# Expert keys: high and low parts of the prompt as one 512-column moving operand, with a second sum added by VectorE

## What was changed

The two separate tensors of the prompt's parts become one tensor with two halves. In the expert-keys stage, the new `key_tile` multiplies `w_hi` with both halves in one matmul of 512 columns, whose two results lie in the two halves of a whole PSUM bank; `w_lo` by the high part adds into the first half with 256 columns as before. ScalarE copies the second half to SBUF, ahead of its split of block 2k+5; VectorE adds the first half to it, which frees the bank; ScalarE applies the gelu in SBUF. Four semaphores of an earlier stage are joined into two (not shown).

```diff
@@ -173,8 +173,8 @@
         here = ExitStack()
         raw_more = sb("raw_more", [P, 4, BLK], scope=here)
         here.close()
-        xs_hi = sb("xs_hi", [P, KT, NT], F32R)
-        xs_lo = sb("xs_lo", [P, KT, NT], F32R)
+        xs = sb("xs", [P, 2, KT, NT], F32R)
+        xs_hi, xs_lo = xs[:, 0], xs[:, 1]
         ident = sb("ident", [P, P])
         iota = sb("iota", [P, P])
         iota16 = sb("iota16", [P, TOPK])
...
@@ -1048,15 +1047,18 @@
                 next_hi(U0 + 2 * k + 4)
                 if group_at(k) is not None:
                     gate_hot(group_at(k))
-                next_hi(U0 + 2 * k + 5)
                 slot = k // 2 % 2
                 if k % 2 == 0 and k >= 4:
                     act.wait_ge(act_stored[slot], 16 * (k // 4))
-                A(gelu_st[:, slot, k % 2, :], ps[:, k % 2, 0:NP], ACT.Gelu_apprx_tanh).then_inc(bank_free, 1)
+                act.wait_ge(w_released, U0 + 2 * k + 2)
+                act.copy(gelu_st[:, slot, k % 2, :], ps[:, k % 2, NP:2 * NP]).then_inc(half_copied, 1)
+                next_hi(U0 + 2 * k + 5)
+                act.wait_ge(bank_free, taken(U_T + k))
+                A(gelu_st[:, slot, k % 2, :], gelu_st[:, slot, k % 2, :], ACT.Gelu_apprx_tanh).then_inc(gelu_done, 1)
                 if group_at(k - 1) is not None:
                     keep_group(group_at(k - 1))
                 if k % 2:
-                    act.wait_ge(bank_free, taken(U_T + k))
+                    act.wait_ge(gelu_done, k + 1)
                     act.dma_start(act_d[k // 2], gelu_st[:, slot].rearrange("p i n -> p (i n)")
                                   ).then_inc(act_stored[slot], 16)
                 if k == DOT_U + DOT_TILES + 2:
...
@@ -1591,9 +1593,18 @@
                    ).then_inc(xs_lo_done, 1)
             ahead, dotted = 4, 0
 
+            def add_halves(k):
+
+                half = gelu_st[:, k // 2 % 2, k % 2, :]
+                dve.wait_ge(half_copied, k + 1)
+                TT(half, ps[:, k % 2, 0:NP], half, ALU.add).then_inc(bank_free, 1)
+
             def next_lo():
 
                 nonlocal ahead
+                k = (WQ0 + ahead - U0 - 5) // 2
+                if WQ0 + ahead == U0 + 2 * k + 5 and k >= 0:
+                    add_halves(k)
                 split_lo(Place(WQ0 + ahead))
                 ahead += 1
 
...
@@ -1766,9 +1777,9 @@
                 next_lo()
                 if group_at(k) is not None:
                     set_hot(group_at(k))
+                next_lo()
                 if k >= P - 2:
                     make_lo(k - P + 2)
-                next_lo()
                 for j in due(k, DOT_U, DOT_TILES, 0, SLOTS):
                     dot()
             assert dotted == SLOTS
...
@@ -2306,8 +2317,25 @@
                                      hot[:, m % 2, 1, t, :], start=True, stop=True)
                 last.then_inc(hot_used, 1)
 
+            def key_tile(k):
+
+                out = ps[:, k % 2, :].rearrange("p (a n) -> p a n", a=2)
+                pe.wait_ge(bank_free, U_T + k + 1)
+                for half in range(2):
+                    n = U0 + 2 * k + half
+                    split_done(Place(n))
+                    for j in range(8):
+                        w, kt = slice(j * P, (j + 1) * P), 8 * half + j
+                        if kt < KT - 1:
+                            pe.matmul(out, w_hi[:, n % 4, w], xs[:, :, kt, 0:NP], start=kt == 0, stop=False)
+                        last = pe.matmul(ps[:, k % 2, 0:NP], w_lo[:, n % 4, w], xs_hi[:, kt, 0:NP], start=False,
+                                         stop=False)
+                        if kt == KT - 1:
+                            last = pe.matmul(out, w_hi[:, n % 4, w], xs[:, :, kt, 0:NP], start=False, stop=True)
+                    last.then_inc(w_released, 1)
+
             for k in range(P):
-                project(Place(U0 + 2 * k), Place(U_T + k), k % 2, xs_hi, xs_lo, NP)
+                key_tile(k)
                 if k == 2:
                     score(2)
                 if k == 14:
```

More of the change, by code:

```diff
@@ L367, in build @@
         v_done, s_out, s_back, s_kept = sem("v_done"), sem("s_out"), sem("s_back"), sem("s_kept")
-        cc_hi_done, cc_lo_done = sem("cc_hi_done"), sem("cc_lo_done")
-        osw_hi_done, osw_lo_done = sem("osw_hi_done"), sem("osw_lo_done")
+        branch_hi_done, branch_lo_done = sem("branch_hi_done"), sem("branch_lo_done")
         gl_loaded, o_taken = [sem("gl_loaded0"), sem("gl_loaded1")], sem("o_taken")
@@ L377, in build @@
             sem("t_scored"), sem("t_read"), sem("t_picked"), sem("t_exped"), sem("r_done"))
-        idx_set, row_used = sem("idx_set"), sem("row_used")
+        idx_set, row_used, gelu_done, half_copied = sem("idx_set"), sem("row_used"), sem("gelu_done"), sem("half_copied")
         row_loaded = [sem(f"row_loaded{i}") for i in range(ROWS)]
@@ L659, in _ @@
                 pool.wait_ge(s, 16 * (3 * KT // 2))
-            pool.wait_ge(osw_lo_done, 1)
+            pool.wait_ge(branch_lo_done, 3)
             pool.dma_start(acc[:], a["xT"]).then_inc(acc_loaded, 16)
@@ L954, in _ @@
                     act.wait_ge(km_used, 2 * NB)
-                    A(cc_hi[:, 0:4, :], cc[:, 0:4, :], ACT.Copy).then_inc(cc_hi_done, 1)
+                    A(cc_hi[:, 0:4, :], cc[:, 0:4, :], ACT.Copy).then_inc(branch_hi_done, 1)
                 if s == SLOT_N - 2:
                     act.wait_ge(v_done, NB)
-                    A(cc_hi[:, 4:8, :], cc[:, 4:8, :], ACT.Copy).then_inc(cc_hi_done, 1)
+                    A(cc_hi[:, 4:8, :], cc[:, 4:8, :], ACT.Copy).then_inc(branch_hi_done, 1)
             act.wait_ge(w_released, OPROJ0)
@@ L965, in _ @@
             act.wait_ge(s_kept, 2)
-            A(osw_hi[:], hb[:, 8:8 + HG, :], ACT.Copy).then_inc(osw_hi_done, 1)
+            A(osw_hi[:], hb[:, 8:8 + HG, :], ACT.Copy).then_inc(branch_hi_done, 1)
             with act.Fori(0, 2) as i:
@@ L1485, in _ @@
                     part = slice(4 * c, 4 * c + 4)
-                    dve.wait_ge(cc_hi_done, c + 1)
+                    dve.wait_ge(branch_hi_done, c + 1)
                     dve.wait_ge(v_done, NB)
                     TT(cc_lo[:, part, :], cc[:, part, :], cc_hi[:, part, :].bitcast(F32), ALU.subtract
-                       ).then_inc(cc_lo_done, 1)
+                       ).then_inc(branch_lo_done, 1)
                 if s < 2 * HG and s % 2 == 0:
@@ L1532, in _ @@
                    ).then_inc(xs_lo_done, 1)
-            dve.wait_ge(osw_hi_done, 1)
-            TT(osw_lo[:], hb[:, 8:8 + HG, :], osw_hi[:].bitcast(F32), ALU.subtract).then_inc(osw_lo_done, 1)
+            dve.wait_ge(branch_hi_done, 3)
+            TT(osw_lo[:], hb[:, 8:8 + HG, :], osw_hi[:].bitcast(F32), ALU.subtract).then_inc(branch_lo_done, 1)
             with dve.Fori(0, 2) as i:
@@ L2175, in _ @@
                     memory_turn(s - M_SLOT)
-            pe.wait_ge(cc_lo_done, 2)
+            pe.wait_ge(branch_lo_done, 2)
             pe.wait_ge(n_kept, 2)
@@ L2186, in _ @@
                         if u:
-                            pe.wait_ge(osw_lo_done, 1)
+                            pe.wait_ge(branch_lo_done, 3)
                             split_done(n + 2)
```

## The computation

```python
gate = jax.nn.softmax(sv, axis=-1)
act = jax.nn.gelu(jnp.einsum('td,thkd->thk', xb, wu[eidx]).astype(jnp.float32))
coef = (gate * act).astype(xb.dtype)
return jnp.einsum('thk,thkd->td', coef, wv[eidx])
```

## Where the time went without the edit

| what | value |
|---|---|
| time, median of 3 runs | 2929.17 us (2928.9 to 2929.29) |
| profiled execution: own time, span | 2928.68 us, 2927.1 us |
| TensorE matmuls busy | 2879.6 us, 98% of the span, 20,681 matmuls |
| VectorE busy | 1985.4 us, 68% |
| ScalarE busy | 1292.8 us, 44% |
| chain of waits: share of TensorE | 91% |
| chain of waits: share of DMA | 5% |
| HBM traffic over the span | 321 GB/s |

### One profiled run, no edit

The page is one execution under the profiler, slowest core; times in us unless marked ns, Lnnn a source line. Parts: engine busy times, 40 slices in busy tenths (PEclk is TensorE's granted clock), DMA queues, the critical chain, the costliest instruction groups (busy, mean ns, idle before and its releaser), DMA issues.

```text
span 2927.1 us, 53085 instructions
## 1 busy us (share of the span) xinstructions
PE 2879.6 (98%) x20681; PEld 2692.4 (92%) x20681; DVE 1985.4 (68%) x2897; ACT 1292.8 (44%) x1701; POOL 519.5 (18%) x406
## 2 busy tenths in 40 slices
PE   8999999999899999999999999999999999999999
PEld 8999999988798899999999999999998888888887
DVE  6638888764333356546788848778865878888875
ACT  5443333554443233333344445555544444444443
POOL 0000000010000011000287827412110111111210
PEclk9999999999999999999999999999999999999999
DMA  7779975468679978776887769999998999999994
GB/s 250 239 267 356 333 278 187 134 237 296 227 290 368 350 278 309 273 264 212 285 217 199 206 206 341 371 364 359 380 359 299 353 357 341 356 351 345 350 346 152
DMA packets 261894, 855.05 MB, mean 292 GB/s; under 512 B 43137, under 2 KB 82081, under 8 KB 240449
## 3 DMA queue, kind: packets, MB, share of 16 engines
q1 hardware_dynamic: 182768, 563.68, 54.5%
q0 software_dynamic: 44832, 245.08, 23.6%
q10 hardware_dynamic: 34096, 43.56, 4.2%
HBM read 800.45 MB, written 139.32 MB: 321 GB/s over the span
## 4 chain that ended last, share of the span: by engine, by line
PE 91%; DMA 5%; DVE 2%; ACT 1%; issue 0%; SPq 0%; DVEq 0%; ACTq 0%
PE ps L1812 21%; PE ps L1814 21%; PE ps L1813 21%; PE ps L2342 8%; PE ps L2340 8%; PE ps L2341 8%; DMA raw<-in_w_u 1%; DMA kv<-in_k_units 1%; DMA raw<-in_w_gate_oproj 1%; PE ps L2305 1%; PE ps L2005 1%; DMA raw<-in_w_memk 1%; PE ps L2000 1%; DVE w_lo L1100 1%; ACT w_hi L727 1%; PE ps L2118 0%
## 5 line engine op out<-in xcount | busy, mean ns | idle before, releaser
L1812 PE MATMUL ps<-xs_hi,w_hi 128*128 128x320 f32 (+1 forms) x4416 | 1328.6, 301 | 7.1 <-DVE xs_lo L1590 4.3
L1813 PE MATMUL ps<-xs_lo,w_hi 128*128 128x320 f32 (+1 forms) x4416 | 1314.9, 298 | 0.0
L1814 PE MATMUL ps<-xs_hi,w_lo 128*128 128x320 f32 (+1 forms) x4416 | 1314.9, 298 | 0.0
L1100 DVE TENSOR_TENSOR w_lo<-raw,w_hi 128x1024 fp32r<-128x1024 f32 x612 | 746.8, 1224 | 664.6 <-ACT w_hi L727 657.2
L727 ACT ACTIVATE w_hi<-raw 128x1024 fp32r<-128x1024 f32 x612 | 646.9, 1059 | 1103.7 <-PE ps L1814 959.6
L1812 PEld LDWEIGHTS ps<-xs_hi,w_hi 128*128 128x128 f32 x4416 | 840.4, 190 | 27.9 <-issue 22.1
L1813 PEld LDWEIGHTS ps<-xs_lo,w_hi 128*128 128x128 f32 x4416 | 840.7, 190 | 0.4
L1814 PEld LDWEIGHTS ps<-xs_hi,w_lo 128*128 128x128 f32 x4416 | 840.1, 190 | 0.0
L2340 PE MATMUL ps<-w_hi,cf_hi 128*128 128x512 f32 x1024 | 398.9, 390 | 0.0
L2342 PE MATMUL ps<-w_hi,cf_lo 128*128 128x512 f32 x1024 | 398.8, 389 | 0.0
L2341 PE MATMUL ps<-w_lo,cf_hi 128*128 128x512 f32 x1024 | 398.8, 389 | 0.0
(11 more groups left out here) (331 smaller groups left out, 2360.4 us busy)
## 6 DMA issues: line engine op xcount, KB each, us to landing
raw<-in_w_u SPq DMA_DIRECT2D x256, 512.0 KB, 6.4
raw<-in_w_gate_oproj SPq DMA_DIRECT2D x136, 512.0 KB, 6.4
raw<-in_w_v SPq DMA_DIRECT2D x132, 512.0 KB, 7.0
raw_more<-in_w_v SPq DMA_DIRECT2D x124, 512.0 KB, 5.8
raw<-in_w_proj SPq DMA_DIRECT2D x120, 512.0 KB, 4.9
o_sw_k<-in_sw_k POOLq DMA_DIRECT2D x32, 1020.0 KB, 7.5
o_sw_v<-in_sw_v POOLq DMA_DIRECT2D x32, 1020.0 KB, 7.3
kv<-in_k_units SPq DMA_DIRECT2D x104, 256.0 KB, 6.5
```

The lines of the kernel that those rows point to most:

```text
L1100: TT(w_lo[:, s, :], raw[:, s, :], w_hi[:, s, :].bitcast(F32), ALU.subtract).then_inc(lo_done, 1)
L1812: pe.matmul(out, a_hi, b_hi, start=start, stop=False)
L1813: pe.matmul(out, a_hi, b_lo, start=False, stop=False)
L1814: return pe.matmul(out, a_lo, b_hi, start=False, stop=stop)
```

## A guess before measuring

The prediction took TensorE to bound the expert-keys stage: 2,929 us less 27 us from joining gives 2,902 us, and some 7 us of that gain lost to a DMA limit gives 2,908 us, range 2,900 to 2,924.

## On the chip

Run time went down by 0.57%.

The changed kernel took 2912.12 us (median of 5 runs, 2908.81 to 2916.76) against 2929.17 us (2927.75 to 2935.57): a ratio of 0.9943, with a 95% interval from 0.9932 to 0.9954, so some 17 us less. The profiled executions are 17.2 us apart (spans 2927.1 and 2909.9 us), and all of it lies in the expert-keys stage: the stage's first matmul starts at 1444.4 us in both traces, and from there to the start of its last one it is 773.5 us before and 756.0 us after.

What follows compares the result with a forecast made beforehand.

Steps and rivals of the forecast that it cites:

- The first step: Expert-keys stage: TensorE sets the end, busy nearly throughout; a matmul costs its start spacing, not the listed 285 ns.
- The second step: Expert-keys matmuls: joining replaces 240 ns by 226.6 ns in each of 2,048 triples, 27 us less, all on the path.
- The third step: Expert-keys stage, some 70 of 128 tiles: DMA queues may not give 3.7% above 372 GB/s; half the gain lost, some 7 us.
- The fourth step: Expert-keys additions off the path: copy and gelu about 0.37 us each, VectorE's add about 0.4 us, VectorE about 90% busy.
- The way to slower: Expert-keys stage: VectorE falls behind, TensorE waits about 0.5 us in each of 70 tiles; about 2,950 us; chance of slower 0.11.

## Afterwards

### Why the prediction was right, and for which part by luck

The main cause is the joining of two 256-column matmuls of the same weights into one of 512 columns: where each triple of matmuls (high by high, high by low, low by high) paid its cost beyond the columns three times, it now pays it twice. With the copy, the addition and the gelu from SBUF in place but the matmuls left apart in 14 of 16 triples, the kernel took 2925.6 us against 2927.9 us before, no difference that the interval (0.9982 to 1.0001) resolves; with them joined it took 2912.1 against 2929.2 us. The forecast was 2,908 us in a range of 2,900 to 2,924, so the direction and the mechanism were right, and the time was 4 us off.

The first step, that TensorE sets the end in the expert-keys stage and that starts count rather than the listed durations, holds: the whole difference of 17 us is in that stage. The Trainium skill (Perfetto Trace Analysis, Tensor Engine Instruction) says that the profiler computes the end of a matmul and does not observe it; the listed 397 ns beside starts 233 ns apart agree.

The second step, 13 ns saved per triple and 27 us in all, was the mis-sized term. It added the spacing of a stream of 512-column matmuls (226.6 ns) to that of a stream of 256-column ones (120 ns) and took 346.6 ns for a pair. Where the two lengths alternate, 67 of the 128 tiles, and most of those without other work, run in a pattern of three pairs, 1,058 ns, 352.7 ns for one; such a tile, 5.760 us before, shortened by 0.107 us and not by 0.213, which is 6.7 ns a triple and not 13. That the alternation makes it, and not the operand in two pieces, is shown: with the long matmul reading 512 adjoining columns the tile stayed at 5.653 us; with eight long matmuls followed by eight short ones, the same operands and the same count, it was 5.567 us, and the spacings were the 227 and 120 ns of the uniform streams. In 67 tiles 0.107 us is missing, about 7 us; the grouping gave 5.1 us back in its trace. In the tiles beside the one-hot matmuls the pattern settles at 347 ns for a pair, and there two tiles together went from 12.41 to 12.01 us, nearly the whole worked-out gain.

The Trainium skill (TensorE: Matmul & The Clock Gate, Back-to-back issue gap) gives the isolated gap as columns divided by 2.4 plus 2.5 ns, and 131 ns for 512 columns in a sustained stream. By the first rule the joining would have saved 2.5 ns a triple, 5 us over 2,048 triples as an estimate. Here a stream of 512 columns runs at 226.6 ns and one of 256 at 120 ns, so 13 ns are beyond the columns; the measurement decides.

The third step, that a DMA limit takes back half of the gain in the 70 tiles with dot products, some 7 us, had the right place to look and the wrong mechanism. Those tiles got nearly all of their gain; what they lost, about 3 us net, went in three stalls of 1 to 2 us, 16 tiles apart. The faster TensorE runs into late key blocks after three of the four 2 MB stores of gates, when four loads of key blocks took 12 to 16 us to land instead of about 7. Before the change the first load behind each of these stores took 13 to 14 us as well, and TensorE lost only some 2 us in the tiles that follow, which stood already inside the 773.5 us. Loading only half of each key block, which took the rate from 374 to 289 GB/s, did not remove the stalls (one run); spreading the same store over eight pieces removed them all and shortened the stage by 5.0 us. Nor was 372 GB/s a limit: with the grouped order and the pieces together the same stretch moved 387 GB/s, and TensorE was busy for 199.74 of 200 us. The Trainium skill (DMA: Bandwidth & Descriptors, Issuing engines are not separate DMA queues) says that transfers issued by different engines share the same 16 DMA engines and interleave; a store on ScalarE's queue that delays loads on SyncE's agrees with it.

The two missing parts, about 7 and 3 us, are the difference between the worked-out 27 and the 17.5 us of the stage. The forecast had taken 7 us off for another reason, and so came out close by luck. With the matmuls grouped by length and the store in pieces, the stage shortened by 26.0 us, and the kernel took 2904.2 us; its interval (0.9903 to 0.9950) still overlaps the changed kernel's, so that sum rests on the traces, not on the times.

The fourth step, that the added work is off the path, held: the addition took 0.418 us (forecast 0.4), the copy 0.372 and the gelu from SBUF 0.417 (forecast 0.37 each), and VectorE went to 86% busy, not 90%. The way to slower, VectorE falling behind and TensorE waiting 0.5 us in each of 70 tiles, did not come: TensorE waited 3.7 us for VectorE between 1850 and 2160 us, in three waits, where VectorE itself waited behind late key blocks, and for nothing once the store was in pieces.

Left open: why alternating lengths settle in one pattern or the other inside TensorE, and how much of the gain of the grouping and of the pieces reaches the kernel's time: the time with either alone is not resolved from the changed kernel's.

### What to carry to other kernels

Joining two matmuls that share their weights saves what one of them costs beyond its columns, up to 13 ns here, as long as TensorE is the limit and the result can be put together on an engine with time to spare. Measure the spacing in the order in which the matmuls will run: long and short ones in turn ran slower than the two streams by themselves, and grouping by length gave it back. When an engine that a ring of loads feeds gets faster, look for bursts on other queues that the ring used to absorb, and cut them in pieces; check that the last piece still lands before what reads it.

### What the runs showed of the hardware that was not expected

- Matmuls of 512 and 256 columns in turn ran in one of two steady patterns, 230 and 117 ns (347 ns) or 233, 114, 232, 118, 241, 120 ns (352.7 ns for a pair), both in one trace.
- A moving operand in two pieces of 256 columns ran exactly as one of 512 adjoining columns (568 matmuls in 100 us in both).
- Loading the key blocks on half of the partitions took the rate from 374 to 289 GB/s, but the DMA share stayed at 0.97.
- Behind a store of 2 MB on ScalarE's queue, 512 KB loads on SyncE's took 11 to 16 us to land in place of about 7. The same bytes in eight pieces left no wait of TensorE from 1850 to 2190 us.
